# Attention of one denoising step: weighted sums of 512 queries as one product, row sums and rotation of the next head moved behind the transposes

### Which function is being tuned?

```python
def block_attention(q, k, v):
    ...
        s = jnp.einsum('bqhd,bkhd->bhqk', qblk, k).astype(jnp.float32) * scale
        p = jax.nn.softmax(s, axis=-1).astype(v.dtype)
        return jnp.einsum('bhqk,bkhd->bqhd', p, v)
    ...
# q and k of a head are normalised before this (rms_norm over nope + rotary parts);
# the latent queries and keys have their rotary part turned (apply_rope)
op = block_attention(qp, kp, vp) @ mla_w_o[j]                   # 128 context queries
os_ = block_attention(qs, concat(kc, ks_), concat(vc, vs_)) @ mla_w_o[j]   # 512 latent queries
```

### Which lines change?

One 512-column product, and the order of the next head's row sums and rotation.

The weighted sums of the 512 latent queries were two products of 256 columns, each behind two of the transposed tiles; they become one of 512 columns behind all four, in one bank of PSUM. `PTH` and `PTL` hold all 512 queries of a key tile side by side. The copy of the result on ScalarE is one of 512 columns. The next head's row sums and rotation move, on TensorE and VectorE, from behind the third transposed tile to behind the fifth. In the last head the two early products of the output projection stay where they were.

```diff
 def tile_order():
         o += [("pt", h, t) for t in range(3)] + ([] if more else ["wpart"])
+        o += [("pt", h, t) for t in range(3, QT)]
         if more:
             o += [("hsum", h + 1), *even(h + 1, "rot")]
-        o += [("pt", h, t) for t in range(3, QT)] + [("ma", h, 0)] * (rows and h > 0)
-        o += [("o", h, 0)]
-        o += [("o", h, 1), ("o", h, 2)]
+        o += [("ma", h, 0)] * (rows and h > 0)
+        o += [("o", h, 0), ("o", h, 1)]
...
-        PTH = sb("PTH", [P, 2, 5, 256], R_HL, F32R)
-        PTL = sb("PTL", [P, 2, 5, 256], R_HL + 10240, F32R)
+        PTH = sb("PTH", [P, 5, LAT], R_HL, F32R)
+        PTL = sb("PTL", [P, 5, LAT], R_HL + 10240, F32R)
...
 TensorE: def weighted(h, g):
-                was_read(pe, ("pt", h, 2 * g - 1))
-                was_read(pe, ("pt", h, 2 * g))
+                for t in range(1, QT):
+                    was_read(pe, ("pt", h, t))
                 for k in range(5):
-                    ins = split3([ps[:, 0, 0:256]], VH[:, k + 1, :], VL[:, k + 1, :],
-                                 [(PTH[:, g - 1, k, :], PTL[:, g - 1, k, :])], k == 0, k == 4)
+                    ins = split3([ps[:, 0, :]], VH[:, k + 1, :], VL[:, k + 1, :],
+                                 [(PTH[:, k, :], PTL[:, k, :])], k == 0, k == 4)
...
-                for t in range(3):
+                for t in range(QT):
                     turn(h, t)
+                    if not more and t == 2:
+                        early_outputs(0, 0)
+                    if not more and t == 3:
+                        early_outputs(1, EARLY - 1)
                 if more:
                     head_sums(h + 1)
                     rotate_queries(h + 1)
-                if not more:
-                    early_outputs(0, 0)
-                for t in range(3, QT):
-                    turn(h, t)
-                    if not more and t == 3:
-                        early_outputs(1, EARLY - 1)
                 if 0 < h < N_ROWS:
                     modulate(h, 0)
                 was_read(pe, ("v", h))
                 weighted(h, 0)
                 weighted(h, 1)
-                weighted(h, 2)
...
 ScalarE:
-                        g, c0 = (t - 1) // 2, (t - 1) % 2 * P
-                        A(PTH[:, g, :, c0:c0 + P], flat(tile2(n))[:, 0:5 * P].rearrange("p (k q) -> p k q", q=P),
+                        A(PTH[:, :, (t - 1) * P:t * P], flat(tile2(n))[:, 0:5 * P].rearrange("p (k q) -> p k q", q=P),
                           ACT.Copy).then_inc(sem("pt_hi"), 1)
...
-                for g in range(3):
+                for g in range(2):
                     n = ("o", h, g)
                     filled(act, n)
-                    a, b = ((0, CTX), (CTX, CTX + 256), (CTX + 256, TOK))[g]
+                    a, b = ((0, CTX), (CTX, TOK))[g]
                     A(O[:, h, a:b], tile2(n)[:, 0, 0:b - a], ACT.Copy).then_inc(free_of(n), 1)
                     if h + 1 == HEADS:
-                        for k in ((2, 3), (4, 5, 6), ())[g]:
+                        for k in ((2, 3), (4, 5, 6))[g]:
                             round_output(k)
...
 VectorE:
-                        g, c0 = (t - 1) // 2, (t - 1) % 2 * P
-                        V.tensor_tensor(PTL[:, g, :, c0:c0 + P], flat(tile2(n))[:, 0:5 * P].rearrange("p (k q) -> p k q", q=P),
-                                        PTH[:, g, :, c0:c0 + P].bitcast(F32), ALU.subtract).then_inc(free_of(n), 1)
+                        at = slice((t - 1) * P, t * P)
+                        V.tensor_tensor(PTL[:, :, at], flat(tile2(n))[:, 0:5 * P].rearrange("p (k q) -> p k q", q=P),
+                                        PTH[:, :, at].bitcast(F32), ALU.subtract).then_inc(free_of(n), 1)
                     if t == 2 and h + 2 == HEADS:
                         split_output(0)
-                    if t == 2 and h + 1 < HEADS:
+                    if t == QT - 1 and h + 1 < HEADS:
                         head_turn(h + 1)
                         rotate_queries(h + 1)
```

More of the change, by code:

```diff
@@ L676, in _ @@
                     move_parts(j + 1)
-            filled(pool, ("o", HEADS - 1, 2))
+            filled(pool, ("o", HEADS - 1, 1))
             pool.wait_ge(sem("stored"), 32)
@@ L1700, in round_output @@
                     filled(act, ("vt", HEADS - 1))
-                was_read(act, ("o", k, 2))
+                was_read(act, ("o", k, 1))
                 A(OH[:, k, :], O[:, k, :], ACT.Copy).then_inc(sem("o_hi"), 1)
@@ L1761, in _ @@
                     spread_copy(("rk", h + 1), RK, NKT)
-            was_read(act, ("o", HEADS - 1, 2))
+            was_read(act, ("o", HEADS - 1, 1))
             round_output(HEADS - 1)
@@ L2720, in _ @@
             link(ins)
-            filled(dve, ("o", HEADS - 1, 2))
+            filled(dve, ("o", HEADS - 1, 1))
             split_output(HEADS - 1)
```

### What does the profiler show before the change?

The page is one execution under the profiler, slowest core; times in us unless marked ns, Lnnn a source line. Parts: engine busy times, 40 slices in busy tenths (PEclk is TensorE's granted clock), DMA queues, the critical chain, the costliest instruction groups (busy, mean ns, idle before and its releaser), DMA issues.

```text
span 1566.4 us, 26496 instructions
## 1 busy us (share of the span) xinstructions
PE 1538.6 (98%) x10775; PEld 1483.5 (95%) x10775; DVE 1113.9 (71%) x1882; ACT 743.6 (47%) x1236; POOL 287.6 (18%) x344
## 2 busy tenths in 40 slices
PE   8989999999999999999999999999999999999998
PEld 6989788899999999999999899989999999999998
DVE  5657877866779746665467999988688468568453
ACT  3435555653544423442235766676365335335332
POOL 0010111000156524453253023221000000000000
PEclk9999999999999999999999999999999999999999
DMA  9332332132354544444333388875203222222322
GB/s 329 110 109 62 110 103 82 36 122 81 96 168 148 162 128 127 155 136 135 113 116 95 78 180 174 175 151 132 81 28 101 88 81 75 88 81 75 91 68 78
DMA packets 142464, 178.12 MB, mean 114 GB/s; under 512 B 13025, under 2 KB 121257, under 8 KB 141320
## 3 DMA queue, kind: packets, MB, share of 16 engines
q1 hardware_dynamic: 120128, 109.68, 22.3%
q0 software_dynamic: 21888, 66.66, 17.2%
q10 hardware_dynamic: 328, 0.10, 0.0%
HBM read 148.93 MB, written 2.79 MB: 97 GB/s over the span
## 4 chain that ended last, share of the span: by engine, by line
PE 87%; DVE 8%; ACT 2%; issue 1%; DMA 1%; POOL 0%; DVEq 0%; ACTq 0%
PE PS L777 23%; PE PS L779 22%; PE PS L782 22%; PE PS L858 5%; PE PS L860 5%; PE PS L859 5%; PE PS L1185 1%; PE PS L1196 1%; PE PS L1138 1%; DVE PTL L2698 1%; DMA MODA<-in_w_mod 1%; DVE WL L2099 0%; PE PS L1161 0%; DVE TMP L2288 0%; DVE X L2441 0%
## 5 line engine op out<-in xcount | busy, mean ns | idle before, releaser
L777 PE MATMUL PS<-HH,WH 128*128 128x320 f32 (+1 forms) x1168 | 269.6, 312 | 2.8 <-DVE HL L2299 2.2
L779 PE MATMUL PS<-HL,WH 128*128 128x320 f32 (+1 forms) x1168 | 266.1, 309 | 0.0
L782 PE MATMUL PS<-HH,WL 128*128 128x320 f32 (+1 forms) x1168 | 265.4, 308 | 0.0
L2425 DVE SCALAR_TENSOR_TENSOR X<-PS,MODV,X 128x128 f32<-128x128 f32 (+2 forms) x216 | 81.6, 434 | 185.4 <-PE PS L782 185.3
L777 PEld LDWEIGHTS PS<-HH,WH 128*128 128x128 f32 x1168 | 194.5, 188 | 7.5 <-issue 3.5
L779 PEld LDWEIGHTS PS<-HL,WH 128*128 128x128 f32 x1168 | 196.0, 188 | 0.0
L782 PEld LDWEIGHTS PS<-HH,WL 128*128 128x128 f32 x1168 | 195.8, 188 | 0.0
L2099 DVE TENSOR_TENSOR WL<-RAW,WH 128x2048 fp32r<-128x2048 f32 (+2 forms) x56 | 126.6, 2261 | 65.1 <-ACT WH L1503 64.9
L777 PE MATMUL PS<-HIDH,WH 128*128 128x320 f32 x704 | 163.0, 312 | 0.3 <-DVE HIDL L2356 0.3
L1867 ACT ACTIVATE BGW<-BGW,SC 128x512 f32<-128x512 f32 x112 | 80.8, 723 | 173.4 <-DVE BGACC L2247 124.0
L699 POOL TENSOR_TENSOR BGACC<-BGACC,BGW 128x512 f32<-128x512 f32 x97 | 132.4, 1365 | 159.8 <-ACT BGW L1867 158.6
(11 more groups left out here) (409 smaller groups left out, 3206.0 us busy)
## 6 DMA issues: line engine op xcount, KB each, us to landing
BGW<-in_w_mod POOLq DMA_DIRECT2D x112, 256.0 KB, 3.0
RAW<-in_ffn_w_gate SPq DMA_DIRECT2D x22, 1024.0 KB, 5.3
RAW<-in_ffn_w_up SPq DMA_DIRECT2D x22, 1024.0 KB, 5.4
MODA<-in_w_mod POOLq DMA_DIRECT2D x48, 256.0 KB, 3.7
RAW<-in_ffn_w_down SPq DMA_DIRECT2D x16, 768.0 KB, 4.7
RAW<-in_ffn_w_down SPq DMA_DIRECT2D x8, 1024.0 KB, 5.1
RAW<-in_conv_w_pw SPq DMA_DIRECT2D x16, 512.0 KB, 5.3
WL<-RAW POOLq DMA_DIRECT2D x8, 1024.0 KB, 9.8
```

Source lines behind the costliest of these rows:

```text
L777: mm(o, wh, xh, start=first, stop=False)
L779: mm(o, wh, xl, start=False, stop=False)
L782: ins = mm(o, wl, xh, start=False, stop=last)
L2425: ins = V.scalar_tensor_tensor(out=X[:, m, t:t + b - a], in0=tile2(n)[:, bank, a:b], scalar=g, in1=X[:, m, t:t + b - a], op0=ALU.mult, op1 ...
```

### How long did it take before?

| what | value |
|---|---|
| time, median of 3 runs (lowest to highest) | 1567.57 us (1566.51 to 1570.05) |
| span of the profiled execution | 1566.4 us |
| TensorE (PE) busy | 1538.6 us, 98% |
| weight loads (PEld) | 1483.5 us, 95% |
| VectorE (DVE) | 1113.9 us, 71% |
| ScalarE (ACT) | 743.6 us, 47% |
| chain that ended last | PE 87%, DVE 8%, ACT 2%, issue 1%, DMA 1% |
| granted TensorE clock, 40 slices | 0.9 of full speed or more in each |

### What was expected?

TensorE was taken to set the pace, busy 98% of the span. Rotating heads +4.4 us, four other heads -1 us, last head +1.3 us summed to +4.7 us: 1572.3 us, range 1569 to 1575.5 us.

### Did it help?

About level: a run takes 0.3% more time than it did.

The changed kernel took 1572.85 us (median of 6 runs, 1570.11 to 1575.61) where the kernel before took 1568.41 us (6 runs, 1566.51 to 1570.05): 4.4 us more, a ratio of 1.003 with a 95% interval of 1.0018 to 1.0041, or 2.8 to 6.4 us. It is slower, by about what was forecast.

A forecast was written before the change was run, and what follows sets the result against it.

The forecast's parts named there:

- The joint product saves little: Weighted sums on TensorE: 15 matmuls of 512 columns against 30 of 256 save 0.0 to 0.2 us a head, about 1 us in all.
- The rotation behind all subtractions: Three heads rotating the next queries: rotation ends 1.55 us later, VectorE idles during rounding; 1.2 to 1.7 us each, +4.4 us.
- the diagonals have no slack: Rotating heads: second diagonals end at 229.38 us, TensorE's spread of them starts by 229.74 us, so a later rotation delays TensorE.
- The other heads gain 1 us in four: Heads without rotation: VectorE idles perhaps 0.3 us less before the diagonals; -1 us over four heads, matmul savings included.
- The last head waits 1.3 us more: Last head: the joint product must wait for the last subtraction, ending 328.13 us; the first half product started at 326.73: +1.3 us.
- The sum: Whole kernel: +4.4 - 1 + 1.3 = +4.7 us, giving 1572.3 us.
- no later stage would absorb the loss: Stages after the attention: none has a wait that would absorb the +4.7 us.
- The strongest way to the other side: Diagonals have more slack, TensorE loses its 0.3 to 0.4 us waits for subtractions: 1565.5 us; chance of faster 0.06.
- The rival: Set for the experiments: joint product's wait for all four subtractions costs in every head, +5 us or more alone; order nothing.

### Why was the prediction right?

**Main cause.** The change made the kernel 4.4 us slower (1568.41 to 1572.85 us) because it lengthened two chains of work for which TensorE had to wait, and shortened almost nothing. In the three heads that rotate the next head's queries, the later rotation delayed the diagonals of inverse roots, for which TensorE then waited: 3.75 us in the profile. In the last head one product of 512 columns had to wait 1.89 us for the last subtraction, where the first of two products had started early, and then ran in part at half clock: 2.82 us. With both places put back as they were, and the joint product kept in the other seven heads, the kernel took 1567.8 us, a ratio of 0.9999 (0.999 to 1.0009) to the kernel before.

**The joint product saves little (forecast 0 to 0.2 us a head): right.** A matmul of 512 columns starts 0.23 us after the one before it, one of 256 columns 0.12 us; 15 of the one take 3.54 us up to the next work, 30 of the other 3.66 us. The Trainium skill's page "TensorE: Matmul & The Clock Gate", section "Back-to-back issue gap", gives for an isolated matmul a gap of N/2.4 + 2.5 ns, which is 216 ns for 512 columns and 109 ns for 256, and for a stream of weight loads and matmuls a sustained 131 ns at 512 columns; the measured 0.23 and 0.12 us are 0.01 to 0.02 us above the first, and the trace does not show the second. So halving the number of matmuls saves about a tenth of a microsecond a head.

**The rotation behind all subtractions costs 1.2 to 1.7 us in each of three heads (forecast 4.4 us): right in mechanism, a little too large.** The three heads lost 0.94, 1.38 and 1.43 us. The step of the forecast that carried it was that VectorE had used the time in which ScalarE rounds the rotated queries for two subtractions, and would now idle: its wait there grew from 0.15 to 1.62 us. With the order changed alone, and two products as before, the three heads lost 3.62 us and the kernel took 1571.72 us, 3.7 us more. The forecast said that the diagonals have no slack; its own rows leave 0.36 us between their end and TensorE's spread of them. The first of the three lost less than 1.2 us most likely because its slack was larger in the profile of before: its last eight modulation matmuls, ahead of the diagonals, took 2.93 us there, in the other two 2.36 and 2.13 us, held up by rows of `w_mod` that land late (eight that follow each other at once take 1.06 us).

**The other heads gain 1 us in four: right in sign, too large.** They gained 0.57 us. What gave it is not shown: with the order changed alone they lost 0.25 us, and with the joint product alone 0.54 us.

**The last head waits 1.3 us more: the step that failed in size.** The product did start 1.55 us later against the first matmul of the context queries (2.41 us behind it, before 0.86 us); the forecast's rows give 1.40 us to the end of the last subtraction, and the product started 0.15 us after that end. Left out was that the granted clock fell to 0.50 behind the wait: from its first to its last matmul the product took 4.82 us where 14 gaps of 0.23 us make 3.22 us and the two products before had taken 3.55 us. So the term was 2.82 us, not 1.3 us. All three profiled kernels with the joint product in the last head show this (2.82, 2.89 and 2.87 us more, a granted clock of 0.50 in the middle), and none of the three without it. In a kernel with the old order in every second head, splitting the last head's product again took the time from 1571.95 to 1567.8 us (11 runs each; 3.1 us by the means).

**The sum.** The terms give +6.0 us in the profile, 1.3 us more than the forecast 4.7 us; the profiled spans differ by only 4.3 us, because 1.7 us went the other way outside the attention, where nothing was changed. The interval of the measured +4.4 us (2.8 to 6.4) holds both 4.7 and 6.0 us. That the medians came out near the forecast is in part luck: the half clock, which the forecast did not have, was offset in the profiles by the smaller cost of the rotation and by these 1.7 us. That no later stage would absorb the loss held: from the attention's end to the next long wait it took 494.7 us before and 494.8 us after.

**The strongest way to the other side, that the diagonals had more slack and short waits would vanish: not so.** The waits of 0.40 us for subtractions in the three rotating heads did vanish (one of 0.23 us came before the row sums in their place), but the diagonals were then what TensorE waited for, 1.0 to 1.24 us in each of these heads.

**The rival, that the joint product's wait costs in every head: not so.** With the product joined in all heads and the old order, TensorE waited 6.8 us for the subtractions in six of the eight heads, and yet these changed by -0.1 us in sum: before the change it had waited there for something else that was late. That kernel took 1573.61 us, as slow as the changed one and as slow as this rival would have it; but its loss in the profile lies in the last head (2.89 us) and in one head in which rows of `w_mod` landed late (1.48 us). The stronger evidence is the kernel with the joint product in seven heads, which took 1567.8 us.

**Open.** That each of the two places costs time is shown by the times; how the 4.4 us divide between them rests on single profiles, and the times do not add up. The order alone cost 3.7 us, the joint product alone 5.6 us, both together 4.4 us, each within some 2 us. With the old order back in the rotating heads of the changed kernel these heads had lost their cost in the profile (0.47 us more than before in place of 3.75 us), but the kernel took 1571.95 us, only 0.9 us less than the changed one; in its profile another head took 1.46 us more, at half clock behind a wait of 1.19 us. How often the half clock comes behind the other waits can't be told from single profiles, and it is a likely part of the spread of the times (1570.11 to 1575.61 us after the change, 1566.51 to 1570.05 us before); no run here isolates the clock from the wait in front of it. Nor is it shown whether the joint product has a part in the late landing of `w_mod`, which came in the last rotating head in two of the three kernels that had the product and the old order there.

### What carries over to other kernels?

Joining two products into a wider one, or moving work behind more of a pipeline, should be judged by the chain that the moved work starts: look for a two-engine exchange (here VectorE, ScalarE, VectorE around the rounding) whose gap other work had filled, and ask what fills it now. Where the stage that consumes it has no slack, most of the gap is lost, here 0.9 to 1.4 us of 1.5 us in each of three heads; where it waits for something else anyway, new waits may cost nothing, here nearly seven microseconds in six heads. And at the end of a chain of stages, where nothing is left to run during a wait, keep products split, so that the first part can start early.

### What did the runs show of the hardware?

The clock was the surprise. Behind a single wait of 1.89 us on TensorE the granted clock fell to 0.50, and six or seven gaps between matmuls of 512 columns were 0.43 us in place of 0.23 us; the product took 1.6 to 1.7 us longer, nearly as much again as the wait. This came in all three profiles that have that wait, at once or after five matmuls at full speed.

Behind other waits it came in some executions only. All six profiled kernels wait 2.04 us for the same sum (`BGSUM`) late in the first feed-forward block, and three show a fallen clock behind it; all wait 2.63 to 2.65 us for ScalarE near 1185 us, and five do; behind the waits of 1.6 and 1.5 us in front of the first head all six do. Behind a wait of 1.19 us in the last head but one it came in one profile of three, and behind 1.81 us in the same place not at all in the only profile that has it.
